# Three of four expert weight row blocks split into lead and rest, and multiplied in three one-pass products

### Which function is being tuned?

```python
logits = (t @ w_router + b_router).astype(jnp.float32)
top_val, top_idx = lax.top_k(logits, TOP_K)          # 4 of 32 experts
weights = jax.nn.softmax(top_val, axis=-1)
...
g = lax.ragged_dot(xs, w_gate, sizes) + b_gate[e_sorted]
u = lax.ragged_dot(xs, w_up, sizes) + b_up[e_sorted]
g = jnp.minimum(g, SWIGLU_LIMIT)
u = jnp.clip(u, -SWIGLU_LIMIT, SWIGLU_LIMIT)
a = (u + 1.0) * (g * jax.nn.sigmoid(SWIGLU_ALPHA * g))
ys = lax.ragged_dot(a, w_down, sizes) + b_down[e_sorted]
```

### Which lines change?

The 48 row-block products of an item are put into six units of 8 (two for each column half of gate and up, and two for w_down), each unit with two halves of four row blocks. In each half, ScalarE copies three of the four row blocks to a rounded one-pass type (the lead, F32R), VectorE subtracts the lead from the weights (the rest, F32R too), and TensorE multiplies in three one-pass products: left lead by weight lead, left rest by weight lead, left lead by weight rest. The fourth row block stays a 4-byte product. The left side (the turned rows and the turned activations) is split in the same way. There are four slots for leads and four for rests; TensorE frees a slot at the end of a half. The extra rows still use 4-byte products, now unit by unit beside the main ones. The buffers of w_gate and w_up, the combine stage's inputs and the embedding stage's outputs are laid out anew, and the combine stage's inputs are loaded during the last item, when its units come free.

```diff
-def experts(nc, I, S, R, w_next, ple, r, pp, items_sb, class_sb, psb, const):
+def experts(nc, I, S, R, ring, rest_y, items_sb, class_sb, psb, const):
...
+        SPLIT, SLOTS = KH - 1, 4
+        SN = SPLIT * HALF
+        quarter = lambda it, n: it[:, n * KH:(n + 1) * KH, :].rearrange("p a b -> p (a b)").rearrange("p (k n) -> p k n", n=HALF)
+        w_g, w_u = ([quarter(ring, 2 * h + t) for h in range(2)] for t in range(2))
+        r, pp, w_next, w_ple = (ring[:, n * KH:(n + 1) * KH, :] for n in range(4))
         w_d = sb("w_d", [P, KC, D])
+        with nc.sbuf_tensor("d_leads", [P, SLOTS, SPLIT, HALF], F32R) as leads:
+            pass
+        space = sb("space", [P, 6, D])
+        rests_own = sb("rests", [P, 2, SPLIT, HALF], F32R)
+        rest_view = rest_y.rearrange("p a b -> p (a b)")[:, 0:2 * SN].rearrange("p (s k n) -> p s k n", s=2, n=HALF)
+        lead = [leads[:, s] for s in range(SLOTS)]
+        rest = [rests_own[:, 0], rests_own[:, 1], rest_view[:, 0], rest_view[:, 1]]
...
+        (xl, xr), xf = (sb(n, [P, 2, SPLIT, P], F32R) for n in ("xl", "xr")), sb("xf", [P, 2, P])
+        (al, ar), af = (sb(n, [P, 2, SPLIT, P], F32R) for n in ("al", "ar")), sb("af", [P, 2, P])
+        x2f, a2f = (sb(n, [P, KC, NT2]) for n in ("x2f", "a2f"))
...
+        def raw(u, t, k):
+            h, q = u // 2, u % 2
+            rows = slice(q * KH + k.start, q * KH + k.stop)
+            return w_d[:, rows, t * HALF:(t + 1) * HALF] if u >= 4 else (w_g, w_u)[t][h][:, rows, :]
...
+            def make_leads(w, u):
+                for t in range(2):
+                    h = 2 * u + t
+                    if not (isinstance(w, int) and w == 0 and h < SLOTS):
+                        act.wait_ge(half_free, 12 * w + h - SLOTS + 1)
+                    act.wait_ge(w_in[u][t], 16 * (w + 1))
+                    if u >= 4 and t == 0:
+                        act.wait_ge(w_in[u][1], 16 * (w + 1))
+                    nc.scalar.copy(lead[h % SLOTS], raw(u, t, slice(0, SPLIT))).then_inc(lead_done, 1)
...
+                    nc.scalar.copy(xl[:, n], psb[2 * n + 1][:, 0:SPLIT * P].rearrange("p (k n) -> p k n", n=P))
+                    nc.scalar.copy(xf[:, n, :], psb[2 * n + 1][:, SPLIT * P:KH * P]).then_inc(xf_done, 1)
...
+            def body(w, first):
+                more = item_class(act, w)
+                before = None if first else item_class(act, w - 1)
+                if not first:
+                    make_leads(w, 0)
+                    turned_a(w - 1, 1)
+                    turned_rows(w)
+                    turned_a2(w - 1, before)
+                else:
+                    turned_rows(w)
+                    make_leads(w, 0)
+                    act.wait_ge(bias_done, 3)
+                make_leads(w, 1)
+                if not first:
+                    weighted_rows(w - 1, before)
+                with act.If(more < 1):
+                    act.sem_inc(x2f_done, 1)
+                with act.Else():
+                    act.wait_ge(x2_ready, w + 1)
+                    nc.scalar.copy(x2f[:, :, :], psb[6][:, 0:KC * NT2].rearrange("p (k n) -> p k n", n=NT2)).then_inc(x2f_done, 1)
+                held(act, act_held)
...
+                make_leads(w, 2)
+                make_leads(w, 3)
+                sigmoid(w, first, 0)
+                make_leads(w, 4)
+                turned_a(w, 0)
+                make_leads(w, 5)
+                sigmoid(w, first, 1)
...
+            def make_rests(w, u):
+                for t in range(2):
+                    h = 2 * u + t
+                    dve.wait_ge(lead_done, 12 * w + h + 1)
+                    v.tensor_tensor(rest[h % SLOTS], raw(u, t, slice(0, SPLIT)), lead[h % SLOTS].bitcast(F32), ALU.subtract).then_inc(rest_done, 1)
+            def rest_rows(w):
+                for n in range(2):
+                    dve.wait_ge(xf_done, 2 * w + n + 1)
+                    v.tensor_tensor(xr[:, n], psb[2 * n + 1][:, 0:SPLIT * P].rearrange("p (k n) -> p k n", n=P), xl[:, n].bitcast(F32),
+                                    ALU.subtract).then_inc(xr_done, 1)
+            def rest_a(w, h):
+                dve.wait_ge(af_done, 2 * w + h + 1)
+                v.tensor_tensor(ar[:, h], psb[2 * h][:, 0:SPLIT * P].rearrange("p (k n) -> p k n", n=P), al[:, h].bitcast(F32),
+                                ALU.subtract).then_inc(ar_done, 1)
...
+            def body(w, first):
+                more = item_class(dve, w)
+                if not first:
+                    make_rests(w, 0)
+                    rest_a(w - 1, 1)
+                    rest_rows(w)
+                else:
+                    rest_rows(w)
+                    make_rests(w, 0)
+                    for k in range(TOP):
+                        dve.wait_ge(list_out[k], 16 * TT)
+                make_rests(w, 1)
+                make_rests(w, 2)
+                selectors(w, first)
+                make_rests(w, 3)
+                take_list(w, first)
+                gated(w, first, 0)
+                make_rests(w, 4)
+                rest_a(w, 0)
+                make_rests(w, 5)
+                gated(w, first, 1)
+                gated_more(w, more)
...
-            def gate_up(w, h, more):
-                cols = slice(h * HALF, (h + 1) * HALF)
-                    pe.wait_ge(wg_in[h][q], 16 * (w + 1))
-                    pe.wait_ge(wu_in[h][q], 16 * (w + 1))
-                    for k in range(q * KH, (q + 1) * KH):
-                        mm(psb[2 * h][:, :], xT[:, k, :], w_g[:, h, k, :], start=k == 0, stop=False)
-                        last = mm(psb[2 * h + 1][:, :], xT[:, k, :], w_u[:, h, k, :], start=k == 0, stop=False)
...
-            def down(w, k, more):
-                if k % 2 == 0:
-                    pe.wait_ge(wd_in[k // 2], 16 * (w + 1))
-                for b in range(2):
-                    last = mm(psb[4 + b][:, :], aT[:, k, :], w_d[:, k, b * HALF:(b + 1) * HALF], start=k == 0, stop=False)
-                if k % 2 and not more:
-                    last.then_inc(wd_free, 1)
...
+            def unit(w, u, whole, l, r_, first_k, to, before=False):
+                for t in range(2):
+                    pe.wait_ge(w_in[u][t], 16 * (w + 1))
+                for t in range(2):
+                    last = mm(to[t], whole, raw(u, t, slice(SPLIT, KH)).rearrange("p k n -> p (k n)"), start=first_k, stop=False)
+                    if before and t == 0:
+                        last.then_inc(unit_free, 1)
+                for t in range(2):
+                    h = 2 * u + t
+                    pe.wait_ge(rest_done, 12 * w + h + 1)
+                    for k in range(SPLIT):
+                        mm(to[t], l[:, k, :], lead[h % SLOTS][:, k, :], start=False, stop=False)
+                        mm(to[t], r_[:, k, :], lead[h % SLOTS][:, k, :], start=False, stop=False)
+                        last = mm(to[t], l[:, k, :], rest[h % SLOTS][:, k, :], start=False, stop=False)
+                    last.then_inc(half_free, 1)
+            def unit_more(u, f, first_k, cols):
+                for k in range(KH):
+                    for j in range(GR):
+                        last = mm(psb[7][j * NT2:(j + 1) * NT2, cols], f[:, u % 2 * KH + k, :],
+                                  raw(u, j // 2, slice(k, k + 1))[:, 0, j % 2 * QW:(j % 2 + 1) * QW], start=first_k and k == 0, stop=False)
+                last.then_inc(unit_free, 1)
+            def gate_up(w, h, first, more):
+                cols, half = slice(h * HALF, (h + 1) * HALF), slice(h * QW, (h + 1) * QW)
                 for q in range(2):
+                    u = 2 * h + q
+                    unit(w, u, xf[:, q, :], xl[:, q], xr[:, q], q == 0, (psb[2 * h][:, :], psb[2 * h + 1][:, :]), before=u == 1 and not more)
+                    if more:
+                        if u == 0:
+                            pe.wait_ge(x2f_done, w + 1)
+                            if not first:
+                                pe.wait_ge(y2_done, w)
+                        unit_more(u, x2f, q == 0, half)
+                    if u == 2:
+                        turn_a(w, 0, more)
                 pe.wait_ge(sel_ready, w + 1)
+                last = mm(psb[2 * h][:, :], sel[:, 0, :], bias_gu[:, cols], start=False, stop=True)
+                if not more:
+                    last.then_inc(unit_free, 1)
                 mm(psb[2 * h + 1][:, :], sel[:, 1, :], bias_gu[:, cols], start=False, stop=True).then_inc(gu_ready, 1)
+                if more:
                     for j in range(GR):
+                        at = h * HALF + j % 2 * QW
+                        last = mm(psb[7][j * NT2:(j + 1) * NT2, half], sel[:, j // 2, 0:NT2].bitcast(F32), bias_gu[:, at:at + QW].bitcast(F32),
+                                  start=False, stop=True)
+                    if h:
+                        last.then_inc(gu2_ready, 1)
             def item(w, first, more):
                 if more:
+                    pe.wait_ge(x2_in, 16 * (w + 1))
```

(188 more changed lines are left out.)

65 lines of the change are left out of this document (20 added, 45 removed).

### What did one profiled run look like?

How to read it: one execution, slowest core, us unless ns; L and a number is a source line. 1 busy time by engine, 2 the same in 40 slices (tenths; PEclk the granted TensorE clock), 3 DMA queues, 4 the chain that set the end, 5 groups by cost and what they waited for, 6 DMA issues and landing times. The chain is left out here.

```text
span 3115.2 us, 30760 instructions
## 1 busy us (share of the span) xinstructions
PE 2874.6 (92%) x10336; PEld 1502.6 (48%) x10337; DVE 1244.2 (40%) x2743; ACT 510.4 (16%) x879; POOL 431.0 (14%) x510
## 2 busy tenths in 40 slices
PE   2887999999998995799999999999999999999967
PEld 1464544444575483344444444444444444444445
DVE  4764589999478455111111111111111111111177
ACT  3202421111233211111011011101101111111121
POOL 0000034110000302310110101011111101111120
PEclk9958999999998997899999999999999999999978
DMA  3343001011100533696977785796966759886753
GB/s 93 52 75 89 28 27 54 24 54 64 48 1 1 187 120 99 233 345 223 341 274 272 252 318 209 268 337 231 333 222 243 287 215 345 298 316 217 281 198 133
DMA packets 275265, 576.79 MB, mean 185 GB/s; under 512 B 50429, under 2 KB 61970, under 8 KB 274166
## 3 DMA queue, kind: packets, MB, share of 16 engines
q1 hardware_dynamic: 241078, 532.28, 48.4%
q0 software_dynamic: 20496, 36.06, 3.3%
q10 hardware_dynamic: 13616, 7.50, 1.0%
HBM read 535.29 MB, written 52.12 MB: 189 GB/s over the span
## 5 line engine op out<-in xcount | busy, mean ns | idle before, releaser
L1713 PE MATMUL banks<-d_w_g,d_xT 128*128 128x512 f32 x1088 | 559.7, 596 | 0.7 <-ACT d_xT L1476 0.7
L1714 PE MATMUL banks<-d_w_u,d_xT 128*128 128x512 f32 x1088 | 556.4, 593 | 0.0
L1752 PE MATMUL banks<-d_w_d,d_aT 128*128 128x512 f32 x1088 | 486.2, 594 | 0.0
L1714 PEld LDWEIGHTS banks<-d_w_u,d_xT 128*128 128x128 f32 x1088 | 207.1, 190 | 261.1 <-issue 261.1
L1713 PEld LDWEIGHTS banks<-d_w_g,d_xT 128*128 128x128 f32 x1088 | 203.2, 190 | 223.1 <-issue 216.9
L1752 PEld LDWEIGHTS banks<-d_w_d,d_aT 128*128 128x128 f32 x1088 | 200.2, 190 | 224.2 <-issue 221.5
L1591 DVE TENSOR_SCALAR d_g_sb<-banks 128x512 f32<-128x512 f32 x68 | 47.0, 692 | 627.7 <-PE banks L1729 620.2
L923 PE MATMUL banks<-hT,b_wring 128*128 128x512 f32 x512 | 222.3, 592 | 0.0
L1563 DVE CAST d_e_f<-d_e_all 128x1 f32<-128x1 int32 x34 | 5.2, 154 | 482.6 <-PE banks L1788 269.4
L1447 POOL DMA_INDIRECT s_ys<-d_y_rows,d_cur x34 | 35.1, 1031 | 1009.7 <-ACT d_y_rows L1516 590.4
L814 DVE MAX8 b_top<-b_score 128x8 f32<-128x1024 f32 (+5 forms) x192 | 171.7, 894 | 6.6
(11 more groups left out here) (392 smaller groups left out, 3597.7 us busy)
## 6 DMA issues: line engine op xcount, KB each, us to landing
d_w_g<-w_gate SPq DMA_DIRECT2D x136, 1024.0 KB, 6.7
d_w_u<-w_up SPq DMA_DIRECT2D x136, 1024.0 KB, 9.4
d_w_d<-w_down SPq DMA_DIRECT2D x136, 1024.0 KB, 6.6
e_ys<-s_ys SPq DMA_DIRECT2D x8, 2048.0 KB, 10.9
b_wring<-w_in SPq DMA_DIRECT2D x7, 2048.0 KB, 7.7
a_x_all<-x SPq DMA_DIRECT2D x8, 512.0 KB, 12.4
s_mix_s<-b_buf SPq DMA_DIRECT2D x16, 256.0 KB, 2.0
s_gate_a<-b_buf SPq DMA_DIRECT2D x16, 256.0 KB, 2.0
```

Of the source, the lines that this page charges most:

```text
L1713: mm(psb[2 * h][:, :], xT[:, k, :], w_g[:, h, k, :], start=k == 0, stop=False)
L1714: last = mm(psb[2 * h + 1][:, :], xT[:, k, :], w_u[:, h, k, :], start=k == 0, stop=False)
L1752: last = mm(psb[4 + b][:, :], aT[:, k, :], w_d[:, k, b * HALF:(b + 1) * HALF], start=k == 0, stop=False)
```

### What were the times without the change?

| what | value |
|---|---|
| time, median of 3 | 3117.58 us (3112.8 to 3117.73) |
| the profiled execution's own time / its span | 3116.92 us / 3115.2 us |
| TensorE matmuls busy | 2874.6 us (92%) |
| VectorE, ScalarE, GpSimd busy | 1244.2, 510.4, 431.0 us |
| TensorE's mean granted clock | 0.957 of full |
| first and last start of a turning of gathered rows (L1697) | 1276.6 and 2941.8 us |
| TensorE busy from 1300 to 2950 us, in the stretches looked at | all of the time, clock 1.00 |

### What was expected?

TensorE was taken to set the expert loop's end, with most of the gain lost in waits. About 3 us won in each of 34 items, 102 us, less some 7 for a later start, gave 95 us: 3022 us, range 2925 to 3105.

### Did it help?

About level: a run takes 0.46% more time than it did.

| | before | after |
|---|---|---|
| time, median | 3117.58 us (3112.8 to 3119.0, 5 runs) | 3130.95 us (3126.23 to 3136.74, 5 runs) |
| span of the profiled execution | 3115.2 us | 3129.3 us |
| TensorE busy | 2874.6 us | 2752.7 us |
| VectorE, ScalarE busy | 1244.2, 510.4 us | 2009.6, 1099.8 us |
| TensorE's mean granted clock | 0.957 | 0.936 |

The ratio of after to before is 1.0046, 95% interval 1.003 to 1.0063: 0.46% slower, about 13 us. TensorE has 122 us less busy time, and the kernel still ends later.

The account below looks back on a forecast made before the run.

Parts of the forecast that it names:

- the new wait: Expert loop, items without extra rows: first activation about 1 us late, then TensorE waits about 4 us after the first w_down unit.
- the work saved: TensorE in the expert loop: 36 row-block products at 0.225 us less each, 8.1 us per item, 275 us over 34 items.
- Items with extra rows: Expert loop, 12 items: third gating also precedes the leads, TensorE's wait is nearer 7 us, about 3 us gain remains.
- The price of extra rows: Kernel before, 12 items: extra 7.1 us for gate and up, estimated 3.5 for down; other items about 46 us.
- Transfers don't set it: Weight loads in the expert loop: 12.6 MB per 43 us needs 293 GB/s, where slices reached 345.
- The later start: Kernel's start: begins some 7 us later, taken off the 102 us gained in the items.
- The other side that was named: Expert loop: branches, register loads, semaphore steps add over 3 us per item; 9 us waits give about 3150; slower: chance 0.13.

### Why was the prediction wrong?

The prediction said 3022 us and faster; the kernel took 3130.95 us and is 0.46% slower. It saw that the new wait would eat most of the gain, and where. Two terms were wrong: the work saved was sized too large, and the slow clock behind the wait was missing.

**The main cause.** The three one-pass products in place of a 4-byte one do shorten TensorE's work, from 44.4 to 38.7 us in an item without extra rows. But VectorE subtracts two leads of the next item from their weights (3.4 us) before it splits the second half of the current item's activations, so TensorE stands idle for 3.8 us in every such item but the last. Behind that the granted clock falls to 1.2 GHz. Idle time (4.2 us, with a second wait of 0.5 us) and half clock (2.1 us) together cost 6.3 us, more than the 5.8 saved. With the activations split first on both engines, and nothing else changed, the kernel took 2971.2 us: 160 us less than the change, and 4.7% less than before.

**The work saved was put at 8.1 us per item; it was 5.8.** This step failed. It compared 0.894 us for a 4-byte product with 3 x 0.223 us for three one-pass ones, both from busy time divided by a count. For the 4-byte products that was too much: each run of products without a break ends in a tail of a full instruction (594 ns, where the next would start after 429). For the one-pass products it was too little: the stretch of 10 us cut products at its edges, which the count of 42 took as whole. The distances between starts are the measure. These are two rows of the timeline of before, each one 4-byte product in two instructions:

```profile
1501.44 1.02 PE L1714 MATMUL banks<-d_w_u,d_xT 128*128 128x512 f32 x2
1502.30 1.02 PE L1713 MATMUL banks<-d_w_g,d_xT 128*128 128x512 f32 x2
```

And three one-pass products of the kernel after:

```profile
1514.35 0.39 PE L1831 MATMUL banks<-rest_y,d_xl 128*128 128x512 f32 x1
1514.58 0.39 PE L1829 MATMUL banks<-d_leads,d_xl 128*128 128x512 f32 x1
1514.80 0.39 PE L1830 MATMUL banks<-d_leads,d_xr 128*128 128x512 f32 x1
```

A 4-byte product takes 0.858 us from start to start (the median distance of its two instructions is 0.429), a one-pass product 0.228. That saves 0.858 - 0.684 = 0.174 us per row block, not 0.225; times the 36 row-block products that changed it is 6.3 us, and 5.8 were found; the last 0.5 us stay open. The difference of 2.3 us per item is 78 us over 34 items. The Trainium skill's page "FP8 and Floating Point Precision", section "TensorE Precision Notes", gives true FP32 four passes through the array; the trace agrees roughly, with 0.858 us beside 4 x 0.228 = 0.912.

**The waits were put at about 5 us per item without extra rows (1 before the first half of the activations, 4 before the second); 4.3 were measured (0.47 and 3.82).** This step held, with its mechanism: a fixed order of work in which the next item's leads and rests stand before the split.

**The clock behind the wait had no term.** This step was left out. After 3.8 us of idle TensorE, the granted clock was 0.51 for 6 us. Over all items without extra rows 2.1 us each were lost; of the 11 with extra rows, where the wait was 3.3 us, 7 lost 1.5 to 1.7 us and 4 nothing. With 16 useless products in the wait (14 in items with extra rows) the clock stayed at full and the kernel took 3072.1 us, 59 less; 50.6 us of that were won in the 33 items behind the first, the rest outside them. The Trainium skill's page "TensorE: Matmul & The Clock Gate", section "HAM oscillation — how this bites in real kernels", tells of a loop that idles once per turn and starts cold again in every turn. This trace agrees: the cost came back in each of the items without extra rows but the last.

**Items with extra rows were to have a wait nearer 7 us and still win 3.** That sum does not come out: 8.1 us saved less 7 leaves 1.1. The wait was 3.3 us, but less work was saved: 57.86 us before, and 53.35 after without wait and lost clock, 4.5 us. The extra rows' gate and up products in pieces of 256 columns took 85.1 us where those of 512 took 77.7 in 11 items, 0.7 us per item. The gain was 0.2 us. The price of extra rows in the kernel before was also misjudged: an item with extra rows took 13.4 us more than one without, not 10.6, and so an item without was 44.4 us and not 46.

**"Transfers don't set it" held.** With the split first, the items ran at 351 GB/s in 39.6 us with no wait for weights. The later start was put at 7 us and was 1.0; 3.3 us more between the loop and the combine stage were not foreseen, and their cause stays open.

**The other side that was named** (9 us of waits from branches and register loads, 3150 us) had the right sign and came near in time by luck, for it had another cause. ScalarE idled 1.4 us at the turn of its loop, within the wait, and the waits did not grow to 9 us; the rest came from the clock and the smaller saving.

### What carries over to other kernels?

When a change gives a helper engine work for the next turn of a loop, put what the main engine waits for now ahead of it, on every engine of the chain: swapping two lines on ScalarE alone made the kernel 2% slower than the change (3199.1 us in a single execution), on ScalarE and VectorE 5% faster (2971.2 us). Price an idle time of TensorE with what the clock does after it, by a window table of the granted clock. Take the cost of a pipelined instruction from the distance between starts, not from busy time over count; here this was 0.858 against 0.894 us, and with it went a good part of the expected gain.

### What did the runs show of the hardware?

A wait of 3.82 us on TensorE cost 1.5 to 3.1 us more in the clock; a wait of 3.28 us cost 1.5 to 1.7 us in 7 items of 11 and nothing in 4; waits of 0.5 us cost nothing in the clock. Useless products in the wait bought this back, so work that nobody needs made the kernel 1.9% faster than the change. The change added 765 us of busy time on VectorE and 589 us on ScalarE, most of it leads and rests, and TensorE's one-pass products kept a median distance of 0.228 us beside them, where the combine stage of the kernel before has 0.227.
